# Zeroing the unused result rows in the first block, and ending TensorE's expert loop one tile earlier

**Trace summary.** One profiled execution on the slowest core, in us unless ns is written; L12 is line 12 of the kernel. 1 busy time (PEld: TensorE's weight loads), 2 busy tenths in 40 slices (PEclk: granted clock), 3 DMA queues, 4 the chain that ended last, 5 costly groups with the idle time before them and its releaser, 6 DMA issues. The chain is left out here.

```text
span 2921.3 us, 35003 instructions
## 1 busy us (share of the span) xinstructions
PE 2455.0 (84%) x11070; PEld 1990.0 (68%) x11071; DVE 1668.4 (57%) x1920; ACT 1134.0 (39%) x1207; POOL 372.4 (13%) x588
## 2 busy tenths in 40 slices
PE   6899999999999335988985999399999899998850
PEld 4677777777788224766864888377887677777640
DVE  4578678668655544655654121564354775657746
ACT  3566556546555111000001111254344664546622
POOL 1032324222300000000000000100000000000024
PEclk9999999999999667999987999699999999999975
DMA  5474565456553463677576564576657977778849
GB/s 113 135 180 127 141 171 149 144 148 167 145 164 109 126 173 145 202 237 250 173 232 194 180 199 153 212 284 244 230 203 276 331 285 269 260 286 324 303 185 351
DMA packets 497391, 598.87 MB, mean 205 GB/s; under 512 B 71520, under 2 KB 342880, under 8 KB 496288
## 3 DMA queue, kind: packets, MB, share of 16 engines
q1 hardware_dynamic: 439984, 398.63, 45.5%
q10 hardware_dynamic: 39264, 131.61, 11.5%
q0 software_dynamic: 18064, 67.64, 6.0%
HBM read 461.87 MB, written 135.93 MB: 205 GB/s over the span
## 5 line engine op out<-in xcount | busy, mean ns | idle before, releaser
L74 PE MATMUL a_ps<-a_h_hi,a_w_hi 128*128 128x512 f32 x1152 | 457.8, 397 | 4.6 <-DVE a_h_lo L649 3.7
L76 PE MATMUL a_ps<-a_h_hi,a_w_lo 128*128 128x512 f32 x1152 | 453.0, 393 | 0.0
L75 PE MATMUL a_ps<-a_h_lo,a_w_hi 128*128 128x512 f32 x1152 | 452.9, 393 | 0.0
L1989 DVE TENSOR_TENSOR w_in_lo<-w_in_raw,w_in_hi 128x2048 fp32r<-128x2048 f32 x128 | 287.5, 2288 | 55.9 <-ACT w_in_hi L1919 55.9
L655 DVE TENSOR_TENSOR a_w_lo<-a_raw,a_w_hi 128x1024 fp32r<-128x1024 f32 x144 | 176.7, 1231 | 246.6 <-ACT a_w_hi L450 246.4
L74 PEld LDWEIGHTS a_ps<-a_h_hi,a_w_hi 128*128 128x128 f32 x1152 | 219.6, 191 | 55.6 <-DVE a_h_lo L649 4.1
L1919 ACT CAST w_in_hi<-w_in_raw 128x2048 fp32r<-128x2048 f32 x128 | 237.5, 1906 | 43.9 <-PEq L1541 27.2
L76 PEld LDWEIGHTS a_ps<-a_h_hi,a_w_lo 128*128 128x128 f32 x1152 | 218.8, 190 | 47.1
L75 PEld LDWEIGHTS a_ps<-a_h_lo,a_w_hi 128*128 128x128 f32 x1152 | 219.4, 190 | 45.4
L74 PE MATMUL e_ps_g<-w_in_hi,e_xt_hi 128*128 (+1 forms) x384 | 160.5, 418 | 52.9 <-DVE w_in_lo L1989 41.7
L1227 ACT ACTIVATE m_gz<-m_ps_z 128x512 f32<-128x512 f32 x32 | 19.2, 600 | 367.6 <-PE m_ps_z L76 367.5
(11 more groups left out here) (374 smaller groups left out, 4834.5 us busy)
## 6 DMA issues: line engine op xcount, KB each, us to landing
a_raw<-in_w_in_dram SPq DMA_DIRECT2D x144, 512.0 KB, 4.3
w_in_raw<-in_expert_w_gate_dram SPq DMA_DIRECT2D x32, 2048.0 KB, 8.3
w_in_raw<-in_expert_w_up_dram SPq DMA_DIRECT2D x32, 2048.0 KB, 13.8
w_down_raw<-in_expert_w_down_dram ACTq DMA_DIRECT2D x31, 2048.0 KB, 13.2
y_slots<-e_y ACTq DMA_DIRECT2D x47, 512.0 KB, 5.4
m_raw<-in_w_s_out_dram SPq DMA_DIRECT2D x64, 256.0 KB, 4.7
m_raw<-in_w_lru_out_dram SPq DMA_DIRECT2D x32, 512.0 KB, 5.4
m_yl<-yl_t POOLq DMA_DIRECT2D x8, 2048.0 KB, 17.5
```

Source lines behind the costliest of these rows:

```text
L74: nc.tensor.matmul(out, l_hi, r_hi, start=start, stop=False)
L75: nc.tensor.matmul(out, l_hi, r_lo, start=False, stop=False)
L76: return nc.tensor.matmul(out, l_lo, r_hi, start=False, stop=stop)
L1989: tt_(lo[:, cols], raw[:, cols], hi[:, cols].bitcast(F32), ALU.subtract).then_inc(done, 1)
```

**Starting point.**

| what | value |
|---|---|
| time, median of 3 | 2921.5 us |
| the profiled execution: its own time, its span | 2923.1 us, 2921.3 us |
| TensorE busy (matmul) | 2455.0 us (84%) |
| VectorE busy | 1668.4 us (57%) |
| ScalarE busy | 1134.0 us (39%) |
| DMA traffic | 598.87 MB, mean 205 GB/s |
| zero fills: count, size, SyncE's stretch of issues | 18, 512 KB each, 37.77 us from 1932.68 |
| DMA share and rate from 1960 to 1980 us | 1.04, 361 GB/s |
| median landing of an input weight load in `front` | 4.3 us (512 KB) |
| DMA share and rate from 400 to 600 us | 0.54, 149 GB/s |
| landing of the last down weight load | 9.0 us (2048 KB) |
| granted TensorE clock from 2775 to 2785 us | 0.83 |

**Task.**

```python
padded = ((counts + MOE_BLOCK - 1) // MOE_BLOCK) * MOE_BLOCK   # MOE_BLOCK = 128
...
def expert_block(args):
    tok, wt, e = args
    xb = h_pad[tok]
    y = (jax.nn.silu(xb @ w_gate[e]) * (xb @ w_up[e])) @ w_down[e]
    return y * wt[:, None].astype(y.dtype)
...
out = jnp.zeros((n_tok + 1, d), h.dtype).at[slot_tok].add(y.reshape(-1, d).astype(h.dtype))[:n_tok]
```

**Patch.**

`front` gets `fill_slots`, called by SyncE once in each unit from unit 4 on: it zeroes two tiles of `y_slots` from tile 32 up to the last, 33 in all, out of a 128 by 128 tile of zeros that was there already. The loop of fills, its tile of zeros and its wait leave `run_experts`, and so do two VectorE steps of `place_tokens`. Stores of used tiles write over their zeros later. TensorE's loop ends one tile earlier, and the last tile's turn of a and its down product stand behind the loop, with two semaphore steps in place of the gate and up products.

```diff
@@ -181,6 +181,8 @@
             "loaded", "exps", "sins", "prepared", "args_ready", "c_steps", "c_turned", "c_lanes", "v_ready", "w_turned", "w_ready", "k_rhs",
             "k_made", "k_ready", "k_placed", "stored", "table_steps", "pack_begun"))
         INPUTS = 16 * 11
+        FIRST_FILLED = 2 * SEQ // P
+        filled = sem("filled")
         (DT, ZR, ZI, ER, CO, SI, RA, RB, MR, MI, WR, WI, X1, X2, X3, X4) = range(16)
         FIRST_BLOCK, BLOCK_UNITS = 7, 5
         begin = lambda b: FIRST_BLOCK + BLOCK_UNITS * b
@@ -239,6 +241,12 @@
                         sp.wait_ge(taken, index[k, U] + 1)
                         sp.dma_start(d["ut"][channel(k), :, :, :, quarter(k) * MQ:(quarter(k) + 1) * MQ].rearrange("t g c m -> (g c) t m"),
                                      uo[:, :, :]).then_inc(u_sent, 16)
+
+                def fill_slots(k):
+                    for t in range(FIRST_FILLED + 2 * (k - 4), FIRST_FILLED + 2 * (k - 3)) if k >= 4 else ():
+                        if t <= MAX_TILES:
+                            sp.dma_start(d["y_slots"][t * P:(t + 1) * P, :].rearrange("p (a d) -> p a d", d=P),
+                                         none[:, :].unsqueeze(1).to_broadcast([P, D_MODEL // P, P])).then_inc(filled, 16)
 
                 def pack_columns(b, lo, hi):
                     return d["s5_pack"][b][:, lo:hi]
@@ -317,6 +325,7 @@
                     if k >= 1:
                         store_u(k - 1)
                     constants(k)
+                    fill_slots(k)
                     load_w(j0 + 2 * RING + 2)
                     load_w(j0 + 2 * RING + 3)
                     if (k, U) in index:
@@ -328,6 +337,7 @@
                 sp.wait_ge(u_sent, 16 * QUARTERS * CBS)
                 sp.wait_ge(gates_sent, 32 * UNITS)
                 sp.wait_ge(y_sent, 32 * UNITS)
+                sp.wait_ge(filled, 16 * (MAX_TILES + 1 - FIRST_FILLED))
 
             @block.tensor
             def _(pe):
@@ -1531,7 +1541,6 @@
         past = sb("past", [P, E - 1])
         turn = sb("turn", [P, E - 1])
         own_expert = sb("own_expert", [P, 2])
-        spare = sb("spare", [1, 1])
         ps_c = cx.enter_context(nc.psum_tensor("q7_ps_c", [P, 512], F32))
         ps_k = cx.enter_context(nc.psum_tensor("q7_ps_k", [P, E, T], F32))
         ps_i = cx.enter_context(nc.psum_tensor("q7_ps_i", [P, 2, MAX_TILES], F32))
@@ -1671,8 +1680,6 @@
                 nc.vector.tensor_reduce(own_expert[:, 1:2], past[:, :], AX.X, ALU.add).then_inc(experts_ready, 1)
                 step(nc.vector.memset(keep["tile_end"][:, 0:1], 0))
                 step(nc.vector.tensor_copy(keep["tile_end"][:, 1:E + 1], end[0:1, :]))
-                step(ts_(spare[:, :], end[0:1, E - 1:E], -1.0, MAX_TILES + 1.0, ALU.mult, ALU.add))
-                step(nc.vector.tensor_copy(keep["tile_end"][:, E + 1:E + 2], spare[:, :]))
                 dve.wait_ge(experts_turned, 1)
                 step(nc.vector.tensor_copy(keep["tile_expert"][:, :, :], ps_e[:, :, :]))
                 step(nc.vector.tensor_copy(keep["slot"][:, :, :].rearrange("p t k -> p (t k)"), slotf[:, :]))
@@ -1738,7 +1745,6 @@
         sem = lambda n: cx.enter_context(nc.semaphore("e8_" + n))
         ident, ids, order = keep["ident"], keep["ids"], keep["order"]
         FK, W, HALF = D_EXPERT // P, W_EXPERT, PART // 2
-        ZEROS = 256
         in_raw, in_lo, in_hi, down_raw, down_lo, down_hi = weights.tensors
         raw_in, down_in = weights.in_landed, weights.down_landed
         idc = sb("idc", [P, 1], U32)
@@ -1750,16 +1756,15 @@
         at_hi = sb("at_hi", [P, FK, P], F32R)
         at_lo = sb("at_lo", [P, FK, P], F32R)
         y = sb("y", [P, D_MODEL])
-        zero = sb("zero", [P, ZEROS])
         ps_t = cx.enter_context(nc.psum_tensor("e8_ps_t", [P, KT, P], F32))
         ps_g = cx.enter_context(nc.psum_tensor("e8_ps_g", [P, D_EXPERT], F32))
         ps_u = cx.enter_context(nc.psum_tensor("e8_ps_u", [P, D_EXPERT], F32))
         ps_a = cx.enter_context(nc.psum_tensor("e8_ps_a", [P, FK, P], F32))
         ps_y = cx.enter_context(nc.psum_tensor("e8_ps_y", [P, D_MODEL], F32))
         (in_hi_split, in_lo_split, down_hi_split, down_lo_split, idc_done, x_in, turned, x_hi, x_lo, g_made, u_made, silu_done, a_done, a_turned, a_hi, a_lo, y_made, y_out,
-         y_sent, filled) = (sem(n) for n in (
+         y_sent) = (sem(n) for n in (
             "in_hi_split", "in_lo_split", "down_hi_split", "down_lo_split", "idc_done", "x_in", "turned", "x_hi", "x_lo", "g_made", "u_made", "silu_done", "a_done", "a_turned",
-            "a_hi", "a_lo", "y_made", "y_out", "y_sent", "filled"))
+            "a_hi", "a_lo", "y_made", "y_out", "y_sent"))
         end_of = lambda eng, e: eng.value_load(keep["tile_end"][0:1, bass.ds(e + 1, 1)], min_val=1, max_val=MAX_TILES - 1)
         tiles = lambda eng: end_of(eng, N_EXPERTS - 1)
 
@@ -1805,21 +1810,13 @@
                 for e in (2, 3):
                     next_loads(e, e % 2)
 
-                used = tiles(sp)
-                sp.wait_ge(idc_done, 1)
-                with sp.Fori(used, MAX_TILES + 1) as t:
-                    sp.dma_start(d["y_slots"][bass.ds(t * P, P), :].rearrange("p (a d) -> p a d", d=ZEROS),
-                                 zero[:, :].unsqueeze(1).to_broadcast([P, D_MODEL // ZEROS, ZEROS])).then_inc(filled, 16)
                 with sp.Fori(2, N_EXPERTS // 2) as i:
                     for j in range(2):
                         next_loads(2 * i + j, j)
-                spare = sp.value_load(keep["tile_end"][0:1, N_EXPERTS + 1:N_EXPERTS + 2], min_val=1, max_val=MAX_TILES)
-                sp.wait_ge(filled, 16 * spare)
-                sp.sem_inc(order, 1)
 
             @block.gpsimd
             def _(pool):
-                nc.gpsimd.memset(zero[:, :], 0.0).then_inc(idc_done, 1)
+                pool.sem_inc(idc_done, 1)
 
                 def gather(t):
 
@@ -1835,7 +1832,7 @@
 
                 gather(0)
                 gather(1)
-                with pool.Fori(0, tiles(pool)) as t:
+                with pool.Fori(0, tiles(pool) - 1) as t:
                     gather(t + 2)
 
             @block.tensor
@@ -1896,7 +1893,8 @@
                 gate(0, 0, 0)
                 up(0, 0, 0)
                 turn_x(1)
-                with pe.Fori(0, tiles(pe)) as t:
+                last_tile = tiles(pe) - 1
+                with pe.Fori(0, last_tile) as t:
 
                     expert, slot = expert_of(t + 1), slot_of(t + 1)
                     gate(t + 1, expert, slot)
@@ -1904,6 +1902,10 @@
                     up(t + 1, expert, slot)
                     turn_x(t + 2)
                     down(t, expert_of(t))
+                turn_a(last_tile)
+                pe.sem_inc(g_made, 1)
+                pe.sem_inc(u_made, 1)
+                down(last_tile, expert_of(last_tile))
 
             @block.scalar
             def _(act):
```

**Forecast.** Around the change TensorE was taken to set the end, in the first block and the expert loop's tail. Sum: 2921.5 - 2.8 (tail) - 0.4 (small steps) + 0.7 (first block) = 2919.0 us, range 2914.0 to 2926.0.

**Outcome.** New time over old: 0.9966, so close to no change.

The changed kernel takes 2913.62 us (median of 6 runs, 2911.91 to 2916.25) and the kernel before 2923.96 us (6 runs, 2919.51 to 2926.66). The ratio is 0.9966, 95% interval 0.9954 to 0.9979, so 9.9 us less (6.1 to 13.5). Run again beside its parts, the same code came out at 2916.13 us, ratio 0.9978 (0.9970 to 0.9987): 6.4 us less (3.8 to 8.8).

A forecast was written before the change was run, and what follows sets the result against it.

The forecast's parts named there:

- only a part of the 12 us of dropped work would come back: Expert loop's tail: of 12.5 us of dropped products, down starts near 2805.2 instead of 2809.59 us, 4.4 us saved.
- the landing of the last down weights: Tail: load issued at 2791.82 us takes 9.0 us, lands near 2800.9; first cast (1.9 us) and subtraction (2.25 us) follow.
- the idle would cost about 1.6 us at the lower clock: Tail: TensorE idles some 8 us before the last down product, which pays about 1.6 us, leaving 2.8 us saved.
- taking the fills out of the expert stage gives about nothing: Expert stage: 18 transfers kept SyncE 37.8 us, but TensorE hardly waits on the expert weights that followed; gain about nothing.
- the fills would cost 0.7 us in the first block: First block: 33 added transfers of 512 byte pieces, delay mostly hidden by early weight loads; 0.7 us added.
- The 0.4 us for the dropped memset and two VectorE steps: Dropped memset and two short VectorE steps: perhaps 0.4 us saved.

**Why the prediction was wrong in size.**

The forecast was 2919.0 us, 2.5 us less than the 2921.5 us known then, with a range from 2914.0 to 2926.0 us, and 0.73 for no change beyond 0.2%. The measured 2913.62 us lies 0.4 us below that range, and with a ratio of 0.9966 the kernel became faster by more than 0.2%, to which 0.17 had been given. The direction was right, the net gain of 2.5 us too small: the traces show 6.0 us in two places, and the times 9.9 and 6.4 us in two sets of runs. Three terms make up the difference between 2.5 and 6.0 us: 1.0 us at the end of the loop, 2.2 us of fills put at nothing, 0.7 us charged to the first block and not found, less 0.4 us of small steps that no trace shows.

The main cause of the measured outcome, as far as it is traced, is the end of the expert loop, with 3.8 of the 6.0 us. Dropping the gate and up products of the tile beyond the last brings the last copy of y (ScalarE's copy of a tile's result) nearer to the one before it, from 18.7 us to between 14.9 and 15.0 us in the traces with the short loop, wherever the fills are, so by 3.7 to 3.8 us. With the loop shortened alone and the fills left in the expert stage the kernel took 2917.2 us against 2922.4 us, ratio 0.9982 (0.9974 to 0.9991). The second cause is the burst of 18 fills in the expert stage, 2.2 us in the trace; with the fills moved alone the kernel took 2919.6 us, and that interval ends at no change (0.9983 to 1.0).

- That only a part of the 12 us of dropped work would come back, as the last tile is its expert's first and waits for its down weights to be split: right. TensorE idles 6.96 us, where about 8 us was forecast. The term was mis-sized by 1.1 us: the down product was forecast to start 4.4 us earlier, and it starts 7.39 us behind the end of the one before it instead of 12.86 us, 5.5 us earlier. The step that was off is the landing of the last down weights, taken to come 9.0 us after its issue, as before. It came after 7.9 us, and after 7.6 to 8.0 us in all six traces with the short loop, against 9.0 us in both with the long one. The long loop has one more gather of x of 512 KB, issued just behind that load; GpSimd's loop was shortened too, and the gather is gone. That it made the landing later fits these eight traces, but no run takes it out alone. So the landing no longer set the cast: ScalarE's queue reached it 8.0 us after the issue in all six.
- That the idle would cost about 1.6 us at the lower clock: right. The first eight products took 0.79 and 0.63 us at 1.2 GHz (granted clock 0.50), the later ones 0.39 to 0.40 us at 2.4 GHz (1.00). With TensorE kept busy in the gap by 24 products without use, the first took 0.50 us and the next ones 0.40 us, and the last step was 13.3 us instead of 14.9 us.
- That taking the fills out of the expert stage gives about nothing: this is the step that failed. Over four tiles the burst cost 2.2 us before the change and 2.8 us in the kernel with the loop shortened alone (74.7 and 75.3 us, against 72.4 us in all six traces without it). The prediction asked whether TensorE waited for the expert weights behind the fills, found hardly a wait on them and stopped. In the trace before the change the loss stood under another name, a wait of 1.94 us for the low part of x. Behind it ScalarE, which also issues the loads of the down weights, came 4.14 us after such an issue to its next cast and not 1.96 us, while SyncE's 18 transfers held the DMA share at 1.04. With the loop shortened alone the gap was 3.20 us, and there the weights behind the fills were late too: ScalarE waited 1.12 us for the gate and 2.00 us for the up weights. With the fills moved alone the gap was 1.97 us and the kernel took 2919.6 us (ratio 0.9991, 0.9983 to 1.0). With the loop short and the fills spread over the same stage it was 1.95 us and the kernel took 2914.9 us (ratio 0.9976, 0.9968 to 0.9985), within the interval of the changed kernel. So by the traces the burst did it, not the bytes. The Trainium skill, page DMA: Bandwidth & Descriptors, section "Issuing engines are not separate DMA queues", says that transfers of all issuing engines run on the same 16 DMA engines and interleave, and that starting them from several engines saves only the sequencer's time; the trace agrees that the transfers of the two engines share them, as ScalarE's load landed 15.1 us after its issue in the burst and 13.9 us in the changed kernel. The gap of 4.14 us shows that the burst also reached what ScalarE itself did next.
- That the fills would cost 0.7 us in the first block: too high, nothing was found. TensorE's wait for split weights is 0.6 us with 0, 33 and 66 transfers, and with 66 the kernel took 2915.1 us (ratio 0.9973, 0.9964 to 0.9983), no slower than with 33.
- The 0.4 us for the dropped memset and two VectorE steps: not shown. From the first count product of the routing to the first gate product it was 32.5 us before, and 32.1 and 32.7 us in two traces of the changed code.

What the two places do not explain, some 4 us of the first 9.9 us, is left open. Much of it can be variation: the same code repeated gave 6.4 us, and the intervals 6.1 to 13.5 and 3.8 to 8.8 overlap. The start of the S5 scan gives no clear answer. It lay at 981.3 to 982.2 us in the three traces without fills in the first block, at 979.2, 979.3, 979.7 and 981.1 us in the four with 33, and at 982.4 us in the one with 66. A small third gain ahead of the scan can't be ruled out from these runs, but the kernel with 66 transfers speaks against the fills as its cause.

**What to carry to other kernels.**

Work beyond the last iteration is worth not its own time but the distance to the next wait behind it; here 12 us of products hid a wait of 7 us for a cast and a subtraction, and the idle had a price at the clock as well. Ask too which transfer goes with the dropped iteration: here one gather less, and the load that the tail waited for landed about 1 us sooner. When a burst of transfers is moved, look not only for waits on the data behind it but at every engine that issues DMAs while it also computes: compare its gap from an issue to its next instruction in and out of the burst. Look at the loads behind the burst in the same queue in more than one trace: here they came just in time in one execution and late in another. In the one trace with the fills spread, spreading cured both as well as moving did.

**What the runs showed of the hardware.**

- An engine's issue of a transfer can be held by a burst of another engine: ScalarE's next cast came 4.14 and 3.20 us after its issue in the two traces with the burst, and 1.95 to 1.97 us in the six others. SyncE's own issue of the second load behind the burst took 6.96 and 9.04 us in those two, and 0.37 to 0.39 us in the others. Which part of the path held it the traces don't show, and no run here separates it.
- The same wait of 2.23 to 2.25 us in the first block was followed by products at 1.2 GHz in six traces (granted clock 0.72 to 0.74 from 434 to 440 us, among them the one before the change and the repeat of the changed code) and by none in two (1.00, in the first trace of that code and in the one with TensorE kept busy at the end). Between the two traces of the same code that is worth about 1.5 us, and it looks like a gain if only two traces are compared. The Trainium skill, page TensorE: Matmul & The Clock Gate, Part 1, says of a kernel's start that the number of products at the lower clock is run-variable; these traces show the same behind a wait in the middle of a kernel.
- Raising the first block's DMA share from 0.54 to 0.77 with stores of 512 byte pieces left TensorE's wait for the split weights at 0.6 us and its busy time in that stretch at 411.1 us (411.2 us before).
